# A decoder block on eight cores: where the softmax sums of the second query tile are added up

## The diff under test

For q = 1, GpSimd now adds the eight unmasked items' probabilities into acc1 (float32) and splits the total into hl1 (two bf16 halves). TensorE keeps its matmul with ones_b for the eight masked items, starting the bank at the first of them, and adds the two halves at item 2 of the next unit (for the last unit after the first u group). ScalarE's inverse sums move from item 0 to item 2 of the next unit, VectorE's normalisation from item 3 to item 5, GpSimd's squares from item 4 to item 9.

```diff
--- before.py
+++ after.py
@@ -294,6 +294,8 @@
     an_c = [at(oC + 2 * h * KB, "an%d" % h, [128, 512], F32) for h in (1, 2, 3)]
     an_0 = [at(oE + 4 * KB, "anq0", [128, 512], F32), at(oE + 6 * KB, "anq6", [128, 512], F32), at(oF + 2 * KB, "anq7", [128, 512], F32)]
     an_front = [an_0[0], an_c[0], an_c[1], an_c[2], an_lo[0], an_lo[1], an_0[1], an_0[2]]
+    acc1 = at(oF + 4 * KB, "acc1", [128, 512], F32)
+    hl1 = at(oF + 6 * KB, "hl1", [128, 2, 512], BF16)
     F0 = [at(oW[2] + (24 + 2 * h if h < 4 else 16 + 2 * (h - 4)) * KB, "F0_%d" % h, [128, 512], F32) for h in range(NH)]
     Q1 = [at(oF + i * KB, "Q1_%d" % i, [128, 512], BF16) for i in range(2)]
 
@@ -419,11 +421,19 @@
 
     adds_to = []
     for it in items:
-        adds_to.append((adds_to[-1] if adds_to else 0) + (it[0] >= 2 and it[2] > 0))
+        adds_to.append((adds_to[-1] if adds_to else 0) + (it[2] > 0 and (it[0] >= 2 or it[0] == 1 and it[8] is None)))
     unit_last = []
     for u in range(NCH * NH):
         unit_last.append(first[u // NH] + (u % NH + 1) * n_of[u // NH] - 1)
 
+    def summed_item(i):
+        q, h, n = items[i][0], items[i][1], items[i][2]
+        return i + 1 if q == 0 else first[1] + 9 * h + n - 8 + 1
+
+    def summed_unit(u):
+        if u < NH:
+            return unit_last[u] + 1
+        return first[1] + 9 * (u - NH + 1) if u < 2 * NH else first[1] + 9 * NH + u - 2 * NH + 1
 
     def kv_slot(q, h, j):
         c = (NH * q if q % 2 else 0) + h * (q + 1) + j
@@ -455,7 +465,9 @@
         st = items[i][0] // 2
         return Ps[st][i % N_P[st]]
 
-    def sums_at(n, last):
+    def sums_at(q, n):
+        if q == 1:
+            return (n,) if n >= 8 else ()
         ks = {3: (0,), 4: (1, 2), 5: (3, 4), 6: (5, 6)}
         if n < 3:
             return ()
@@ -637,7 +649,7 @@
 
 
             e.wait_ge(s_PV, first[2])
-            e.wait_ge(s_L, first[2])
+            e.wait_ge(s_L, summed_unit(2 * NH - 1))
             e.dma_start(out=BS[:].rearrange("p h t -> p (h t)"), in_=bs_d[0:1, :].partition_broadcast(128)).then_inc(s_gconst, 16)
             store_mTa(1)
 
@@ -891,20 +903,23 @@
 
                 q, h, n, nkb, j, oe, b, c0, mask = items[i]
                 u = unit_of(i)
-                if n == 0 and u >= 1:
+                n0 = 8 if q == 1 else 0
+                if n == n0 and u >= 1:
                     e.wait_ge(s_lnl, u)
-                e.matmul(ps[PS_M][:, c0:512], lhsT=ones_b[:], rhs=p_buf(i)[:, 0:512 - c0], start=(n == 0), stop=(n == nkb - 1)).then_inc(s_L, 1)
+                e.matmul(ps[PS_M][:, c0:512], lhsT=ones_b[:], rhs=p_buf(i)[:, 0:512 - c0], start=(n == n0), stop=(q == 0 and n == nkb - 1)).then_inc(s_L, 1)
 
             def sums(u):
 
-                e.wait_ge(s_hl, u - 2 * NH + 1)
-                e.wait_ge(s_lnl, u)
-                if u % NH == 0:
-                    e.wait_ge(s_am, u // NH)
-                if u == 2 * NH:
-                    e.wait_ge(s_nm, 2)
-                e.matmul(ps[PS_M][:], lhsT=ones_b[:], rhs=hlm[:, 0, :], start=True, stop=False)
-                e.matmul(ps[PS_M][:], lhsT=ones_b[:], rhs=hlm[:, 1, :], start=False, stop=True).then_inc(s_L, 1)
+                e.wait_ge(s_hl, u - NH + 1)
+                if u >= 2 * NH:
+                    e.wait_ge(s_lnl, u)
+                    if u % NH == 0:
+                        e.wait_ge(s_am, u // NH)
+                    if u == 2 * NH:
+                        e.wait_ge(s_nm, 2)
+                hl = hlm if u >= 2 * NH else hl1
+                e.matmul(ps[PS_M][:], lhsT=ones_b[:], rhs=hl[:, 0, :], start=(u >= 2 * NH), stop=False)
+                e.matmul(ps[PS_M][:], lhsT=ones_b[:], rhs=hl[:, 1, :], start=False, stop=True).then_inc(s_L, 1)
 
             def attention_steps(st):
                 a, z = first[2 * st], first[2 * st + 2]
@@ -918,7 +933,9 @@
                     PV(i)
                     u, n = unit_of(i), items[i][2]
                     if st == 0:
-                        for k in sums_at(n, items[i][3] - 1):
+                        if u > NH and n == 2:
+                            sums(u - 1)
+                        for k in sums_at(u // NH, n):
                             sum_one(i - n + k)
                         if (u, n) == (TAIL_U, 8):
                             attention_squares(0)
@@ -1009,6 +1026,8 @@
                 for i in range(8):
                     by_feature("u", t, i // 4, i % 4, hT[t])
                     gating_steps(t - 1, i)
+                    if t == 0 and i == 0:
+                        sums(2 * NH - 1)
                     if t == 0 and i == 3:
                         attention_squares(1)
                     if t == 0 and i == 5:
@@ -1256,16 +1275,17 @@
                 before = i - N_P[st]
                 if before >= 0:
                     e.wait_ge(s_PV, before + 1)
-                    if st == 0:
-                        e.wait_ge(s_L, before + 1)
-                    elif items[before][0] >= 2:
-                        e.wait_ge(s_acc, adds_to[before] + (items[before][2] == 0))
+                    q0, n0, mask0 = items[before][0], items[before][2], items[before][8]
+                    if q0 == 0 or q0 == 1 and mask0 is not None:
+                        e.wait_ge(s_L, summed_item(before))
+                    elif st == 0 or q0 >= 2:
+                        e.wait_ge(s_acc, adds_to[before] + (n0 == 0))
                 tb = Ts[st][i % 3]
                 s = oe * NOB + j * 4 + b
                 e.activation(out=p_buf(i)[:, 0:N], in_=tb[:, 0:N], func=AF.Exp, bias=NEGF[:, s, h:h + 1], scale=1.0).then_inc(s_P, 1)
 
             def inverse_sums(u):
-                e.wait_ge(s_L, unit_last[u] + 1 if u < 2 * NH else first[2] + u - 2 * NH + 1)
+                e.wait_ge(s_L, summed_unit(u))
                 if u >= 1:
                     e.wait_ge(s_an, u)
                 if u in (TAIL_U, 2 * NH, 3 * NH):
@@ -1309,10 +1329,12 @@
                 yield
                 for i in range(a, z):
                     u, n = unit_of(i), items[i][2]
-                    if st == 0 and n == 0 and u > 0:
+                    if st == 0 and n == 0 and 0 < u <= NH:
                         inverse_sums(u - 1)
                     if i + ahead < z:
                         exp(i + ahead)
+                    if st == 0 and n == 2 and u > NH:
+                        inverse_sums(u - 1)
                     if st == 0 and (u, n) == (TAIL_U, 10):
                         attention_rsqrt(0)
                     if st == 1 and n == 2 and u > 16:
@@ -1542,7 +1564,7 @@
                     if i + ahead < z:
                         T(i + ahead)
                     u, n = unit_of(i), items[i][2]
-                    if n == 3 and u > 16 * st:
+                    if n == (5 if NH < u < 2 * NH else 3) and u > 16 * st:
                         normalise(u - 1)
                     if u == (TAIL_U, 16 + NH)[st]:
                         n_mean = (9, 11)[st]
@@ -1892,8 +1914,10 @@
                 N = 512 - c0
                 u = unit_of(i)
                 e.wait_ge(s_P, i + 1)
-                a = accm[u % 2]
+                a = accm[u % 2] if q >= 2 else acc1
                 if n == 1:
+                    if NH < u < 2 * NH:
+                        e.wait_ge(s_hl, u - NH)
                     e.tensor_tensor(out=a[:], in0=p_buf(i - 1)[:], in1=p_buf(i)[:], op=ALU.add).then_inc(s_acc, 1)
                 else:
                     e.wait_ge(s_acc, adds_to[i] - 1)
@@ -1901,13 +1925,14 @@
 
             def split(u):
 
-                a, m = accm[u % 2], u - 2 * NH
+                a, m = accm[u % 2] if u >= 2 * NH else acc1, u - NH
+                hl = hlm if u >= 2 * NH else hl1
                 e.wait_ge(s_acc, adds_to[unit_last[u]])
                 if m >= 1:
-                    e.wait_ge(s_L, first[2] + m)
-                e.tensor_copy(out=hlm[:, 0, :], in_=a[:]).then_inc(s_hl2, 1)
+                    e.wait_ge(s_L, summed_unit(u - 1))
+                e.tensor_copy(out=hl[:, 0, :], in_=a[:]).then_inc(s_hl2, 1)
                 e.wait_ge(s_hl2, m + 1)
-                e.tensor_tensor(out=hlm[:, 1, :], in0=a[:], in1=hlm[:, 0, :], op=ALU.subtract).then_inc(s_hl, 1)
+                e.tensor_tensor(out=hl[:, 1, :], in0=a[:], in1=hl[:, 0, :], op=ALU.subtract).then_inc(s_hl, 1)
 
             def square(u):
                 q, h = u // NH, u % NH
@@ -1933,7 +1958,12 @@
                         add(i)
                         if n == items[i][3] - 1:
                             split(u)
-                    if n == 4 and u > 16 * st:
+                    elif u >= NH:
+                        if items[i][8] is None:
+                            add(i)
+                        if n == 7:
+                            split(u)
+                    if n == (9 if NH <= u < 2 * NH else 4) and u > 16 * st:
                         square(u - 1)
                     yield
```

## What the kernel has to compute

```python
s = jnp.einsum('bqhd,bkhd->bhqk', qi, k, preferred_element_type=jnp.float32) * scale
s = s + Fq[..., :, None] - F[:, :, None, :]
...
s = jnp.where(causal[None, None], s, -jnp.inf)
p = jax.nn.softmax(s, axis=-1)
return jnp.einsum('bhqk,bkhd->bqhd', p.astype(v.dtype), v)
```

## The kernel as it stood

| | |
|---|---|
| median of three runs | 3271.36 us (3211.98 to 3320.12) |
| the profiled execution's own time | 3202.96 us |
| its span on the slowest core | 3201.4 us |
| TensorE (PE) busy | 3108.3 us (97%) |
| VectorE (DVE) busy | 1423.5 us (44%) |
| ScalarE (ACT) busy | 889.9 us (28%) |
| GpSimd (POOL) busy | 940.0 us (29%) |
| TensorE's share of the chain that ended last | 92% |

### One profiled run, no edit

The page is one execution under the profiler, slowest core; times in us unless marked ns, Lnnn a source line. Parts: engine busy times, 40 slices in busy tenths (PEclk is TensorE's granted clock), DMA queues, the critical chain, the costliest instruction groups (busy, mean ns, idle before and its releaser), DMA issues.

```text
span 3201.4 us, 46408 instructions; the slowest of 8 cores (3192.3 to 3201.4 us)
## 1 busy us (share of the span) xinstructions
PE 3108.3 (97%) x15183; PEld 1475.5 (46%) x15183; DVE 1423.5 (44%) x2284; ACT 889.9 (28%) x1413; POOL 940.0 (29%) x963
## 2 busy tenths in 40 slices
PE   6999999999999999999999999998999999999996
PEld 4555555444444444444444444443444444444442
DVE  4313233663446365656656565436232233223226
ACT  3232213662232244343444434121101100100012
POOL 1242311221003356556555665142200000000005
PEclk9999999999999999999999999999999999999998
DMA  9576537662135555455445544635644444344446
GB/s 199 145 164 152 138 77 119 136 125 66 40 104 186 129 102 103 98 104 101 112 104 97 104 96 81 144 106 184 163 79 75 79 79 76 73 76 79 79 76 174
DMA packets 94280, 354.43 MB, mean 111 GB/s; under 512 B 9952, under 2 KB 32608, under 8 KB 63072
## 3 DMA queue, kind: packets, MB, share of 16 engines
q0 software_dynamic: 26304, 167.82, 30.6%
q1 hardware_dynamic: 47808, 163.71, 17.7%
q10 hardware_dynamic: 19936, 19.92, 1.8%
HBM read 475.12 MB, written 52.49 MB: 165 GB/s over the span
## 4 chain that ended last, share of the span: by engine, by line
PE 92%; DMA 4%; DVE 2%; issue 1%; ACT 1%; POOL 0%; SPq 0%; DVEq 0%; ACTq 0%; POOLq 0%
PE ps L1083 27%; PE ps L1101 27%; PE ps L809 12%; PE ps L777 5%; PE ps L888 4%; PE ps L818 3%; PE ps L993 3%; PE ps L876 3%; PE ps L995 3%; PE ps L796 1%; DMA Vs<-vst 1%; DVE X L1737 1%; DMA wring<-w_out_b 1%; PE ps L896 1%; DMA Wv<-w_v 1%
## 5 line engine op out<-in xcount | busy, mean ns | idle before, releaser
L1083 PE MATMUL ps<-h2T,wring 128*128 128x512 bf16 x4096 | 926.2, 379 | 2.8 <-DVE h2T L1705 1.6
L1101 PE MATMUL ps<-aT,wringb 128*128 128x512 bf16 x4096 | 923.1, 379 | 2.6 <-DVE X L1760 2.0
L1083 PEld LDWEIGHTS ps<-h2T,wring 128*128 128x128 bf16 x4096 | 400.5, 98 | 479.5 <-issue 8.0
L1101 PEld LDWEIGHTS ps<-aT,wringb 128*128 128x128 bf16 x4096 | 399.7, 98 | 478.4 <-issue 6.0
L1900 POOL TENSOR_TENSOR accm<-accm,Pm 128x512 f32<-128x512 f32 (+3 forms) x416 | 435.8, 1048 | 208.7 <-ACT Pm L1265 185.5
L1760 DVE TENSOR_TENSOR X<-X,ps 128x512 f32<-128x512 f32 x512 | 344.6, 684 | 323.0 <-PE ps L1101 322.7
L809 PE MATMUL ps<-hT,W 128*128 128x512 bf16 x2048 | 479.4, 379 | 0.1
L1265 ACT ACTIVATE Pm<-Tm,NEGF 128x512 bf16<-128x512 f32 x448 | 302.6, 676 | 498.7 <-DVE Tm L1509 268.2
L1509 DVE SCALAR_TENSOR_TENSOR Tm<-ps,Fm 128x512 f32<-128x512 f32 x448 | 283.2, 632 | 296.6 <-PE ps L876 259.9
L1375 ACT ACTIVATE aT<-ps 128x512 bf16<-128x512 f32 x256 | 152.2, 595 | 852.2 <-DVE ps L1755 851.7
L1755 DVE SCALAR_TENSOR_TENSOR ps<-ps,R 128x512 f32<-128x512 f32 x256 | 178.7, 698 | 444.1 <-PE ps L1083 442.7
(11 more groups left out here) (165 smaller groups left out, 2141.9 us busy)
## 6 DMA issues: line engine op xcount, KB each, us to landing
wringb<-w_ff POOLq DMA_DIRECT2D x68, 1024.0 KB, 8.7
wring<-w_ff POOLq DMA_DIRECT2D x64, 1024.0 KB, 8.9
wring<-w_out_b SPq DMA_DIRECT2D x26, 1024.0 KB, 5.9
xq<-x_ext SPq DMA_DIRECT2D x16, 1024.0 KB, 12.5
xq<-x_own SPq DMA_DIRECT2D x16, 1024.0 KB, 8.8
X<-x_own SPq DMA_DIRECT2D x16, 1024.0 KB, 11.8
out<-X SPq DMA_DIRECT2D x16, 1024.0 KB, 4.4
KVm<-KTs SPq DMA_DIRECT2D x56, 256.0 KB, 4.5
```

The lines of the kernel that those rows point to most:

```text
L1083: ins = e.matmul(ps[PS_FF[m_f1(p, fg, n) % 3]][:], lhsT=wring[slot_of[piece]][:, c, j * 128:(j + 1) * 128], rhs=h2T[hf][:, c, :], start=(i ...
L1101: ins = e.matmul(ps[PS_FF[m % 3]][:], lhsT=wring2[slot_of[piece]][:, c, j * 128:(j + 1) * 128], rhs=aT[:, hf, c, :], start=(c == 0), stop= ...
```

## Expected

TensorE was taken to set the pace: 10.4 us saved by 48 net matmuls, less 2.4 us of added waiting, gave 8 us net, from the 3271 us median to 3263 us, range 3188 to 3305 us.

## On the chip

The kernel needs nearly the same time, 0.41% less.

The kernel after the change takes 3198.61 us (median of six runs); its ratio to the kernel before is 0.9959, with a 95% interval from 0.9942 to 0.9976. That ratio is 13 us, and the interval reaches from 8 to 19 us. The median of 3271 us of the kernel before was lifted by disturbed runs, which the ratio leaves out; with further runs it came down to 3229.5 us and, in the runs beside the experiments, to 3208.9 us.

The account below looks back on a forecast made before the run.

Parts of the forecast that it names:

- The absolute 3263 us: Whole kernel: forecast time after the change, 8 us below the median of 3271 us before.
- A matmul is worth its start-to-start time: TensorE, second query tile: removing a 512-column matmul saves about 0.216 us, not the 379 ns of its row.
- The give-back of 0.3 us per head: Unmasked blocks: ScalarE's logarithm and exponential fall among short blocks, adding 0.3 us of waiting per head, 2.4 us.
- The two halves, charged at their full time: TensorE, second query tile: two added matmuls per head, 16 in all, each counted at 0.216 us.
- The sum of 10.4 us: TensorE, eight heads: 64 ones_b matmuls out, 16 halves in, net 48 x 0.216 us saved.
- GpSimd off the path: Second query tile: GpSimd's sums and split, about 9.9 us per head of 16.9 us, keep up and stay hidden.
- the 2.0 us that were forecast: Unmasked blocks: GpSimd falls behind by 7 x 0.29 us, hidden because a probability buffer is reused six blocks (5.2 us) later.
- The feared way: Exponentials wait for GpSimd's sums at 1.155 us per block: 16 us lost against 10.4 gained, 3277 us; no separate chance given.
- The last head: End of the second query tile: closing the last head's sums hides behind a u group; no size given.

Follow-up runs that it names:

- second profile: The kernel after the change run once more, unchanged, as reference beside the experiments: ratio 0.9962 to the kernel before, second-tile stages of 121.4 to 124.1 us.

## Looking back

### Why the prediction was right in the matmuls and wrong in the waits

**What was forecast.** A gain of 8 us, 0.25% of the time, with 95% on no change beyond 2%. Measured were 13 us, ratio 0.9959 (0.9942 to 0.9976). The direction was right, the size too small: 8 us lies at the very edge of the interval. The absolute 3263 us hung on the first median of the kernel before, 3271 us, which further runs brought down to 3208.9; the kernel after takes 3198.6 us, inside the range of 3188 to 3305 only because that range was wide.

**Main cause.** A head of the second query tile is sixteen items, blocks of 128 keys, and each has S (the matmul with the keys), an exponential on ScalarE and PV (the matmul with the values). TensorE paces the eight heads, and an ordinary head became 1.86 us shorter (16.36 to 14.50 us). Of this, 1.30 us is six net matmuls of 0.216 us, and 0.57 us a wait of TensorE for ScalarE that disappeared. With six S matmuls per head issued twice, so that TensorE had as many 512-column matmuls as before, the head took 15.79 us: 1.29 us given back, 0.57 us kept.

**A matmul is worth its start-to-start time: right.** 48 matmuls at 0.216 us were forecast as 10.4 us, and the doubled ones cost 0.215 us each. The Trainium skill (TensorE: Matmul & The Clock Gate, section Back-to-back issue gap) gives 216 ns for 512 columns by its formula for a single matmul and 131 ns as a sustained figure in a stream of weight loads and matmuls; every queue here shows 0.21 to 0.22 us at the granted clock of 1.00, so the formula agrees and the lower figure does not. It holds only where no wait stands: see the halves below.

**The give-back of 0.3 us per head: the step that failed.** The prediction took off 2.4 us, because ScalarE's logarithm and exponential for the inverse sums would now fall among short blocks and make TensorE wait longer. In fact the kernel before already waited there, 0.57 us in an ordinary head, at PV of item 3, since the inverse sums at item 0 stood ahead of the exponential of item 3. The blocks there were short before the change too: items 0 to 2 had no sum matmul, and their PVs stood 0.86 us apart. I had read only the total of TensorE's idle time ahead of PV (5.0 us, shown shorter than it was) and not asked which item it fell on, nor that the change moves those very instructions to item 2. Instead of minus 2.4 us the term was about plus 4.4 us: 0.57 us in six heads, 0.97 us in the third, and nothing in the first, which waits 0.36 us before and after. With it the stage comes out: between its first and its last T (VectorE's scale and gate) lie 64 matmuls taken out and 14 put in, 10.8 us, and 10.8 + 4.4 is the 15.2 us measured on a core without a late load.

**The two halves, charged at their full time: wrong as well, and why the wait vanished.** The sum of 10.4 us charges the 16 matmuls that add GpSimd's halves with 3.5 us. Four runs show that they cost nearly nothing, since they stood where TensorE would otherwise wait. With the halves and the inverse sums put back to the old place, at the end and the start of a head, GpSimd still adding, the head took 14.63 us and the wait at item 3 was 0.14 us. With the halves cut to 64 columns there, the head stayed at 14.63 us and the wait was 0.51 us. With both at item 2 of the next head, as the change has them, it took 14.50 us and there was no wait. With the halves cut there it took 14.42 us, 0.08 us less and not 0.38, and a wait of 0.29 us appeared at item 6.

So in either place the exponentials behind ScalarE's inverse sums, and not TensorE's queue alone, hold the head at 14.4 to 14.6 us, and the 0.43 us of the halves fit in. Counted this way, the head with the old place and the cut halves is 1.73 us shorter than before, just the eight sum matmuls taken out, the full halves there add nothing, and moving them with the inverse sums to item 2 gave the last 0.13 us. Both accounts are of the same 1.86 us: 1.30 + 0.57 or 1.73 + 0.13. What the move alone would give, with all sums left on TensorE, no run shows.

**GpSimd off the path: right, with its lag too small.** An addition took 1.16 us as forecast, but the additions of a head started 1.30 us apart, each behind the one before, against blocks of 0.87 us. So GpSimd fell further behind than the 2.0 us that were forecast: the last addition of a head began 2.4 to 3.0 us after its exponential had ended (core 2). It caught up in the masked items. ScalarE waited for it 0.4 to 2.4 us in the whole stage, and TensorE never. The feared way, heads paced by GpSimd and 3277 us, did not happen.

**The last head: nearly right.** From the last T of the tile to the last gelu of the first projection, the time grew from 209.6 to 210.3 us, of which the two halves are 0.43 us.

**What was not foreseen.** A core without a late load gained 136.6 - 121.4 = 15.2 us in the stage, 14.5 us after the 0.7 at its end. On others the heads, now shorter, ran into the loads of the coming head's query tile: 0.4 to 4.7 us of waiting on seven of eight cores, stages up to 129.2 us. The longest wait, 3.7 us, was followed by 5.7 us at a granted clock of 0.50, with matmuls of 512 columns 0.43 us apart, and that head lost 6.4 us in all. On average a stage took 124.3 us, in a second profile 122.9 us. In the profiled execution after, four cores, the slowest among them, also waited 2.2 to 8.1 us for values in the first tile, ahead of the changed items, against at most 1.9 us in the one profile before; in the second profile it was 0.8 to 4.9 us on four cores, two of them others, so whether the change makes it likelier is open. The kernel's time is that of its slowest core. That these waits are the reason why the kernel gained 13 us and not 14.5 is likely but not shown, since the interval (8 to 19 us) holds both. Loading the query tile ahead of the keys only moved the wait to keys, values and the gate row (stages 121.4 to 127.1 us). What delays these loads is not settled.

### What to carry to other kernels

Before pricing a matmul that is taken out or added, walk one period of the loop (one head here) start by start and find where TensorE already waits and for whom: work added inside such a gap is free (0.43 us of matmuls here), and work removed beside it may gain nothing. If a change moves a short chain of another engine, such as the logarithm and exponential of a softmax sum, look up which instruction queues behind it, in the old place and in the new one. And a stage made 9% shorter can run into its own prefetches, so look at what they have to spare.

### What the runs showed that was not expected

- ScalarE 64% busy (38.57 of 60 us between 640 and 700 us, before) still made TensorE wait in every head: three exponentials, logarithm, exponential and one more exponential in a row take 4.2 us (683.63 to 687.80 us), while TensorE reaches the PV that needs the last one sooner.
- Two matmuls of 512 columns cut to 64 gained 0.00 us per head in one place and 0.08 us in another, while six added ones cost 1.29 us.
- A wait of 3.7 us for a load cost its head 6.4 us, because the granted clock stood at 0.50 for the 5.7 us behind it.
- Loads of 128 KB landed after 5.1 to 8.1 us on a core before and after 6.5 to 14.4 us on a core after whose stage was 5% shorter.
